# Retention and pooling encoder block on eight cores: three of the first tiles of x loaded through ScalarE's DMA queue

### What is the reference?

```python
h = rms_norm(x, norm_in)                          # x: (1, 1024, 1024) float32
proj = einsum('bsd,de->bse', h, w_in)             # 1024 -> 10240
a_in, a_gate, q, k, v, r_gate, g_a, g_b = split(proj)
ya = pool_mixer(a_in, w_pool, pool_scale) * silu(a_gate)   # trailing means over 2/4/8/16 tokens
ya = einsum('bsc,cd->bsd', ya, w_a)
yb = retention(rotary(q), rotary(k), v) * silu(r_gate)     # 4 heads, chunks of 64, decayed, normalised
yb = einsum('bsc,cd->bsd', yb, w_b)
merged = sigmoid(g_a) * ya + sigmoid(g_b) * yb
x = x + einsum('bsd,de->bse', merged, w_o)
return rms_norm(x, norm_out)
```

### What was edited?

The pieces 4, 6 and 8 of x, which are its third, fifth and seventh tile, are no longer issued by SyncE. ScalarE issues them ahead of everything else that it does. SyncE goes through the same order without them. The places in memory, the semaphores that the splits wait for and the order of the splits stay as they are.

```diff
@@ -97,6 +97,9 @@
 
     _, first, last = (X_PIECES if what == "x" else WK_PIECES)[n]
     return last - first + (2 * KT if (what, n) == ("wk", 0) else 0)
+
+
+SECOND_QUEUE = tuple(("x", n) for n in (4, 6, 8))
 
 
 def head_places():
@@ -459,6 +462,9 @@
 
             return s_f[:, h, :] if h < HEADS - 1 else s_last[:]
 
+        def from_head(what, n):
+            return head[HEAD_PLACES[what, n]].rearrange("(p c) -> p c", p=P)
+
         block_ = ctx.enter_context(nc.Block())
 
         @block_.sync
@@ -497,11 +503,10 @@
                     src = wstream[n]
                 sp.dma_start(raw[r], src).then_inc(raw_in[r], 16)
 
-            def from_head(what, n):
-                return head[HEAD_PLACES[what, n]].rearrange("(p c) -> p c", p=P)
-
             newest |= {0: 0, 1: 1}
             for what, n in FIRST_PIECES:
+                if (what, n) in SECOND_QUEUE:
+                    continue
                 if what == "x":
                     k, first, last = X_PIECES[n]
                     sp.dma_start(x_from[k][:, first:last], from_head(what, n)).then_inc(x_in[n], 16)
@@ -884,6 +889,9 @@
                 return nc.scalar.activation(dst[:, i * HALF:(i + 1) * HALF], proj[proj_bank(name, i)][:], ACT.Sigmoid,
                                             scale=rs[:, OWN:OWN + 1])
 
+            for what, n in SECOND_QUEUE:
+                k, first, last = X_PIECES[n]
+                nc.scalar.dma_start(x_from[k][:, first:last], from_head(what, n)).then_inc(x_in[n], 16)
             act.wait_ge(ones_s, 1)
             copy(table_row[:], ones[:])
             for step in WORK:
```

### Where does the old version spend its time?

One profiled execution on the slowest core, in us unless ns is written; L12 is line 12 of the kernel. 1 busy time (PEld: TensorE's weight loads), 2 busy tenths in 40 slices (PEclk: granted clock), 3 DMA queues, 4 the chain that ended last, 5 costly groups with the idle time before them and its releaser, 6 DMA issues.

```text
span 325.7 us, 4713 instructions; the slowest of 8 cores (304.2 to 325.7 us)
## 1 busy us (share of the span) xinstructions
PE 315.4 (97%) x1440; PEld 267.0 (82%) x1440; DVE 227.0 (70%) x246; ACT 176.3 (54%) x255; POOL 9.4 (3%) x22
## 2 busy tenths in 40 slices
PE   8799999999999999999999999999999998999992
PEld 7588887889888888988888888888898986888882
DVE  1585777794992312786635997998769649799992
ACT  4781727563202423524423873976676449795942
POOL 0000010000003000000000000000000002000000
PEclk9888888888888888888889999999999999999998
DMA  7999397968177393349993499789999997989501
GB/s 164 300 327 330 143 265 235 309 229 253 43 229 251 96 297 103 120 157 289 338 329 121 139 313 324 250 247 305 361 330 341 341 286 238 301 273 334 180 0 64
DMA packets 22487, 77.80 MB, mean 239 GB/s; under 512 B 2496, under 2 KB 3008, under 8 KB 22464
## 3 DMA queue, kind: packets, MB, share of 16 engines
q1 hardware_dynamic: 22000, 76.07, 72.8%
q0 software_dynamic: 320, 1.18, 1.2%
q10 hardware_dynamic: 144, 0.26, 0.2%
HBM read 76.98 MB, written 0.52 MB: 238 GB/s over the span
## 4 chain that ended last, share of the span: by engine, by line
PE 90%; ACT 3%; DMA 2%; issue 1%; SPq 1%; DVE 1%; POOL 0%; POOLq 0%; ACTq 0%; DVEq 0%
PE pair L539 13%; PE pair L541 12%; PE pair L540 12%; PE proj L539 10%; PE proj L541 10%; PE proj L540 10%; PE proj L627 5%; PE turn L716 5%; PE turn L540 3%; PE turn L541 3%; PE turn L539 3%; DMA x_raw<-in_head 2%; PE turn L700 2%; PE proj L640 1%; ACT ring_hi L814 1%
## 5 line engine op out<-in xcount | busy, mean ns | idle before, releaser
L1039 DVE TENSOR_TENSOR ring_lo<-w_raw,ring_hi 128x1024 fp32r<-128x1024 f32 x46 | 55.4, 1222 | 32.6 <-ACT ring_hi L814 31.6
L814 ACT ACTIVATE ring_hi<-w_raw 128x1024 fp32r<-128x1024 f32 x46 | 48.0, 1055 | 36.6 <-PE proj L541 20.2
L539 PE MATMUL pair<-x_hl,wk_hi 128*128 128x512 f32 x126 | 55.4, 440 | 1.7 <-DVE x_hl L1042 1.7
L540 PE MATMUL pair<-x_hl,wk_hi 128*128 128x512 f32 x126 | 54.1, 429 | 0.0
L541 PE MATMUL pair<-x_hl,wk_lo 128*128 128x512 f32 x126 | 54.0, 429 | 0.0
L539 PE MATMUL proj<-ring_hi,own_hi 128*128 128x512 f32 x90 | 37.8, 420 | 0.0
L541 PE MATMUL proj<-ring_hi,own_lo 128*128 128x512 f32 x90 | 36.9, 410 | 0.0
L540 PE MATMUL proj<-ring_lo,own_hi 128*128 128x512 f32 x90 | 36.9, 410 | 0.0
L539 PEld LDWEIGHTS pair<-x_hl,wk_hi 128*128 128x128 f32 x126 | 27.1, 215 | 8.1 <-issue 2.7
L1039 DVE TENSOR_TENSOR ring_lo<-raw_pooled,ring_hi 128x1024 fp32r<-128x1024 f32 x25 | 29.7, 1220 | 5.5 <-ACT ring_hi L814 5.3
L814 ACT ACTIVATE ring_hi<-raw_pooled 128x1024 fp32r<-128x1024 f32 x25 | 25.7, 1056 | 13.1 <-PE proj L541 12.9
(11 more groups left out here) (178 smaller groups left out, 566.6 us busy)
## 6 DMA issues: line engine op xcount, KB each, us to landing
w_raw<-in_wstream SPq DMA_DIRECT2D x71, 512.0 KB, 6.8
raw_pooled<-in_wstream SPq DMA_DIRECT2D x29, 512.0 KB, 9.4
raw_keys<-in_wstream SPq DMA_DIRECT2D x12, 512.0 KB, 10.9
w_raw<-in_x_rows SPq DMA_DIRECT2D x10, 512.0 KB, 6.3
x_raw<-in_head SPq DMA_DIRECT2D x6, 512.0 KB, 11.8
raw_pooled<-in_x_cols SPq DMA_DIRECT2D x3, 512.0 KB, 6.1
raw_keys<-in_x_cols SPq DMA_DIRECT2D x3, 512.0 KB, 9.4
w_raw<-in_head SPq DMA_DIRECT2D x5, 256.0 KB, 5.8
```

Of the source, the lines that this page charges most:

```text
L539: nc.tensor.matmul(dst, a_hi, b_hi, start=first, stop=False)
L540: nc.tensor.matmul(dst, a_hi, b_lo, start=False, stop=False)
L814: return nc.scalar.activation(dst, src, ACT.Copy, scale=scale)
L1039: return nc.vector.tensor_tensor(dst, src, hi.bitcast(F32), ALU.subtract)
```

### How long did it take before?

| | us |
|---|---|
| time, two runs | 328.81 and 348.2, median 338.5 |
| the profiled execution's own time | 327.3 |
| its span, slowest core | 325.7 |
| spans of the eight cores | 304.2 to 325.7 |
| PE busy | 315.4 (97%) |
| DVE, ACT busy | 227.0 (70%), 176.3 (54%) |
| DMA | 77.80 MB, mean 239 GB/s |
| chain that ended last | PE 90%, ACT 3%, DMA 2% |

### What was predicted before the run?

TensorE, busy nearly throughout after its early wait, was taken as the bound, so the third tile's product start decides. To the faster time, 328.8 us, a loss of 2.0 us was added: 330.8 us, range 327.8 to 334.5.

### What happened to the run time?

Change in run time: -5.1%.

| | before | after |
|---|---|---|
| executions | 10 | 11 |
| lowest and highest, us | 327.82 and 348.2 | 312.01 and 334.87 |
| median of all, us | 329.04 | 333.05 |
| profiled execution, its time and slowest span, us | 327.3 and 325.7 | 312.04 and 310.4 |
| mean granted clock, by core | 0.902 to 0.906 on four cores, 0.990 to 0.998 on four | 0.987 to 0.996 on all eight |

The ratio of the change is 0.9493 with a 95% interval of 0.9454 to 0.9531: faster by 5%. The median of all executions, 333.05 us, is above that of before; the mean is 324.3 us, against 329.4 us before (its one execution of 348.2 us left out).

What follows compares the result with a forecast made beforehand.

Steps and rivals of the forecast that it cites:

- Step 1: TensorE's start: only the moment the product of x's third tile starts counts, and a shift reaches the end one to one.
- the 2.0 us of its sum: Third tile's product: the loss taken, below the 2.5 us of even sharing, as the second queue may get less.
- Step 2: Third key-weight piece on SyncE's queue: sharing the engines with 1.57 MB of x, its bytes are through at about 13.5 us.
- the reckoned chain: From the third weight piece's split to the third tile's end: 1.25 us and 3.08 us at ScalarE and VectorE.
- the sum of 2.5 us: Third tile: 17.8 instead of 15.3 us, 2.5 us lost if the two queues share evenly.
- Step 3: ScalarE's start: three issues of 0.45 us each delay its table load by 1.4 us; about 0.3 us, off the path.
- Step 4: TensorE's clock: longer wait holds 0.81 some 60 us further, 9 us more, 339.7 us; slower by over 2% had chance 0.07.
- the rival with the clock: Strongest way to over 2% slower (chance 0.07): 0.81 holds some 60 us into the part granted 0.93, 339.7 us.

### Why was the prediction wrong?

**What happened, outright.** The gain does not come from loading the tiles sooner; it comes from TensorE's clock. In the profiled execution of the kernel before, the granted clock of two pairs of neighbouring cores falls to 0.81 from about 11 us to about 171 us, and these cores end at about 325 us where the other cores end at 304 to 309 us. At 513 matmuls instead of 592 in the same 124.7 us, a stretch of 160 us costs some 21 us by estimate, and the spans differ by 19 us in the mean. Call a pair low when the mean clock of its two cores is under 0.95. In 33 executions of the kernel before on three chips, 83 of 132 pairs were low, and no execution was free of them. With the change TensorE's first real product starts 0.6 to 3.5 us later, core by core, with pauses of 1 to 2 us around it, and then only 9 of 72 pairs are low: 10 of 18 executions have none and take 312 to 314 us, the other 8 have one or two and take 333 to 335 us. That a delay of TensorE is enough, without the second queue, is shown by the kernel before with nothing but its first product held by some 6 us: 314.5 to 315.3 us in all four executions against 329.3 us, no low pair in 16, with the loads exactly as before. That the delay is also what acts in the changed kernel is the plain reading, but it is argued: no run had the second queue without a later start of TensorE on a chip where the clock could gain. The clock levels 1.00 and 0.50 in these rows are 2.4 and 1.2 GHz; 0.81 is a level between.

**Step 1, that the place of the third tile's product decides, and a shift of it reaches the end one to one: right for the work, wrong as the whole account.** It supposed that the clock stays as it was. On the four cores that were at full clock before too (2, 3, 6 and 7) the third tile's product starts 1.8, 4.7, 3.0 and 2.9 us later after the change, and the spans are 1.1, 5.1, 1.7 and 1.9 us longer: 3.1 and 2.5 us in the mean, so nearly one to one. Executions with a low pair went from about 329 us to 333 to 335 us. Both go the way of the forecast, but further than the 2.0 us of its sum, twice as far where a low pair sets the time. And the row with 0.81 stood in the profile, with cores beside it at 1.00; so an effect of 2 us was reckoned with care while the same profile showed some 19 us between two kinds of cores running the same program.

**Step 2, the landing of the third weight piece: the mechanism right, the size too small.** The prediction held that the 0.5 MB tiles of x on the other queue share the DMA engines with the weights and delay them, since the fixed order of the splits waits for the weights first. That is what the trace shows. It reckoned that the moment of low traffic at 4 to 5 us would be filled (it was 61 GB/s before and 123 after), which put the landing at about 13.5 us and the product at 17.8, and took 2.0 of the 2.5 us. Measured on the slowest core after: split at 15.68, product at 19.90, 4.6 us later than the 15.30 of the slowest core before. From the split on the reckoned chain held: 4.2 us to the product against the 4.3 reckoned. The bytes were nearly as reckoned, 3.19 MB moved by 14.0 us. The missed term is what lies between the moment when the bytes up to a piece have moved and its landing: pieces issued behind it had moved half a MB too, 1.7 us more. And where the sum of 2.5 us allowed for an uneven sharing and took 2.0, the landing came later still. With the third tile alone on the second queue the weight was split at 12.0 us in the mean of the cores, against 10.6 before and 14.9 with three tiles, and the time did not change, 332.07 against 332.21 us on its chip. The Trainium skill, DMA: Bandwidth & Descriptors, section Issuing engines are not separate DMA queues, says that transfers started by different engines run on the same 16 DMA engines and interleave, and that a second issuer saves only the issue time. The trace agrees: the first weight's landing went from 2.4 to 5.4 us.

**Step 3, ScalarE's three issues off the path: not contradicted.** The prediction put them off the critical path. They took 1.38 us and moved the table load from 1.34 to 2.54 us, but the first weight was split at 6.59, after a wait of 2.44 us for its DMA. That is 3.0 us later than the 3.56 of before, by its late landing and not by the issues.

**Step 4, the rival with the clock: the right quantity, the wrong sign. This is the step that failed.** The sum gave the clock no term, and the rival beside it let the low level last longer after a longer wait, 339.7 us; a way by which the low level goes away had no place, and faster by over 2% had a chance of 0.02. The rival also read the 0.93 of 80 to 325 us as one level, where it is a mean of 0.81 until 171 us and 1.00 from there. The runs show the reverse of its sign: a TensorE that starts its real work later or in pieces is less often put at 0.81, and an execution free of it is some 20 us shorter. Nor was the low stretch drawn out: where a profiled execution shows it as one stretch, it lasted about 160 us, with a start at 11 or at 19.5 us, and the low cores of the changed kernel have a mean clock of 0.89 to 0.91, against 0.90 to 0.91 in the profiled execution of before. The range of 327.8 to 334.5 us holds most of the group with a low pair (332.8 to 334.9 us), but not the other.

**What stays open.** Which feature of the early work counts. Long idle stretches are not needed: the changed kernel with its pauses mostly filled by products on ones had 4 low pairs of 24, and the kernel before without warm-up 13 of 32, where the kernel before had 32 of 44 on their chip. The kernel before with its first real product held to 12.4 to 13.1 us and TensorE kept on ones until 9 to 11 us had 6 of 24, where the kernel before had 23 of 44; there three of eight cores began their real products at full clock in the profiled execution, and five at half. All fit the guess that early real products at full clock make the low level likely; none proves it, and it decides nothing for a single core: in the profiled execution of before, core 7 started its first real product at 7.52 us and worked on without a wait until 13 us, just as cores 1, 4 and 5 did, and kept 1.00. How closely the cores of a die start together was not varied on its own, so that stays a rival. And since the chips differed from run to run, the shares of two edits are compared with less certainty than each with its own before.

The mechanism in the chip was not observed. The Trainium skill, TensorE: Matmul & The Clock Gate, Part 1, describes a peak-current limiter that takes a whole die's clock to 13/16 (81.2%) once a third core of it runs dense matmuls, holds it while the load lasts, and is not tripped by all-ones operands. Its level agrees with the 0.81 of the rows, and that the filled kernel's products on ones did not bring the low level back fits; that fewer pairs were low without the warm-up on ones (13 of 32 against 32 of 44) fits less well. That it takes the whole die and holds while the load lasts does not agree: here cores 0 and 1 were at 0.81 and cores 2 and 3 of the same die at 1.00 in one execution, and from 175 us on the clock was 1.00 again with PE busy for 143.8 of the next 145 us.

### What carries over to other kernels?

Read the granted clock by core and by stretch before pricing a change in an all-core kernel: where cores with the same program differ by some 19 us in span, a shift of a few us in TensorE's early work can be worth more by the clock than by its own length, and only with some probability. Give such a change's outcome as two times with chances, and test it by moving TensorE's start alone. And a load sent early through a second queue is not free: it takes its share of the same engines from what is needed first, so put only what is needed next on it; the third tile alone cost nothing measured, on a chip where it also gained nothing. Last, check a granted clock of 1.00 at the start of a kernel against the length of the products themselves.

### What did the runs show of the hardware?

- The level of 0.81 came by pairs of neighbouring cores (0 and 1, 2 and 3, 4 and 5, 6 and 7), at about 11 us or about 19.5 us, and lasted about 160 us in the two profiled executions that show it as one stretch (to about 171 us in the kernel before, to about 180 us without warm-up, where it began at 19.5), with TensorE busy on both sides of its end. On three chips the kernel before had 28 of 44, 32 of 44 and 23 of 44 pairs so.
- Chips differ: on one of the four used for experiments, all pairs had a mean clock of 0.81 to 0.94 in every execution of five kernels, with a clock that moved between levels to the end, and no edit of the start changed that. There the kernel before took 332.2 us instead of about 329, and the hold that gained 14.5 us elsewhere lost 4.0 us.
- After the pause of TensorE of 5 to 7 us in the held kernel the clock is 0.50 and comes back to 1.00 some 3 to 5 us into the products that follow; at 0.50 the first four real products take 3.75 us instead of 1.88, and the held kernel still gained. After shorter pauses of 1 to 3 us the clock was 0.50 on some cores and 1.00 on others.
- At 0.81 TensorE gets through 513 matmuls in 124.7 us, at 1.00 through 592: 13% fewer, where the clock is 19% lower.
- Without warm-up the first four real products take 3.75 us on all eight cores while the clock column reads 1.00: before its first change the column did not show the half clock.
